# The diagonal of each expert slot made by VectorE instead of ScalarE

### What is the reference?

```python
# h = rmsnorm(x, norm2_g); q = h @ wq; scores against two key sets, top 16 of each, top 16 of the sums
gates = jax.nn.softmax(sc.astype(jnp.float32), axis=-1)
...
act = jax.nn.gelu(jnp.einsum('td,thkd->thk', xb, u[ib]).astype(jnp.float32), approximate=False)
a = (act * gb).astype(xb.dtype)
return jnp.einsum('thk,thkd->td', a, v[ib])
```

### Which lines change?

VectorE makes the diagonal: one instruction multiplies the constant 0/1 pattern by the dot product after Gelu (a value per partition) and by the gate. ScalarE keeps Gelu alone. VectorE waits for Gelu of the same slot, for the gates at a head's first slot, and for TensorE's use of the diagonal buffer, in its own program order, right behind the dot product.

```diff
@@ VectorE, slot(n)
                 v.scalar_tensor_tensor(u[n % RING], u[n % RING], 1.0, h2[g], ALU.mult, ALU.mult,
                                        accum_out=dots[:, n:n + 1]).then_inc(S["dot"], 1)
+                k, at = divmod(n, TOPK)
+                dve.wait_ge(S["gelu"], n + 1)
+                if at == 0:
+                    dve.wait_ge(S["gates"], k + 1)
+                if n >= DIAGS:
+                    dve.wait_ge(S["vd"], n - DIAGS + 1)
+                v.scalar_tensor_tensor(diag[:, n % DIAGS], pair[:, 0:T], dots[:, n:n + 1],
+                                       gates[:, k, at:at + 1].broadcast_to([P, T]), ALU.mult, ALU.mult).then_inc(S["diag"], 1)
@@ ScalarE
             def slot(n):
-                k, at = divmod(n, TOPK)
                 act.wait_ge(S["dot"], n + 1)
-                s.step(f(dots[:, n:n + 1], dots[:, n:n + 1], ACT.Gelu))
-                if at == 0:
-                    act.wait_ge(S["gates"], k + 1)
-                s.step(f(wts[:, n % DIAGS:n % DIAGS + 1], gates[:, k, at:at + 1], ACT.Copy, scale=dots[:, n:n + 1]))
-                if n >= DIAGS:
-                    act.wait_ge(S["vd"], n - DIAGS + 1)
-                f(diag[:, n % DIAGS], pair[:, 0:T], ACT.Copy, scale=wts[:, n % DIAGS:n % DIAGS + 1]).then_inc(S["diag"], 1)
+                f(dots[:, n:n + 1], dots[:, n:n + 1], ACT.Gelu).then_inc(S["gelu"], 1)
```

More of the change, by code:

```diff
@@ L190, in build @@
         zsum = sb("zsum", [P, 2])
-        dots, wts = sb("dots", [P, NHK]), sb("wts", [P, DIAGS])
+        dots = sb("dots", [P, NHK])
         sumsq, xstat = sb("sumsq", [P, 4]), sb("xstat", [P, 4, 4])
@@ L236, in build @@
                                  "O osq oms ors on ON mixhg y x1 xsq xpr xms xrs xroot XT hT q_ps qn qT_ps qnT s_ps ss_sb "
-                                 "H2 h2 sx gx rows gates dot diag vd xf fin").split()}
+                                 "H2 h2 sx gx rows gates dot gelu diag vd xf fin").split()}
         act_steps, dve_steps = sem("act_steps"), sem("dve_steps")
```

### Where does the old version spend its time?

How to read it: one execution, slowest core, us unless ns; L and a number is a source line. 1 busy time by engine, 2 the same in 40 slices (tenths; PEclk the granted TensorE clock), 3 DMA queues, 4 the chain that set the end, 5 groups by cost and what they waited for, 6 DMA issues and landing times.

```text
span 602.7 us, 5569 instructions; the slowest of 8 cores (593.2 to 602.7 us)
## 1 busy us (share of the span) xinstructions
PE 458.4 (76%) x1790; PEld 168.8 (28%) x1790; DVE 339.3 (56%) x815; ACT 220.6 (37%) x587; POOL 152.9 (25%) x137
## 2 busy tenths in 40 slices
PE   3989999999868989989878682855666665666564
PEld 1433644546323323323433240310210120000000
DVE  1263276348468777868376585477456537543343
ACT  0234443123326563375435141533232432422222
POOL 0100201103322323433215241443232343233300
PEclk9989999999869979999888795776675595555555
DMA  7999871117999999999996999999999999999991
GB/s 229 312 319 322 277 279 35 36 41 250 310 338 301 333 341 331 342 339 333 341 321 209 319 339 302 347 360 314 340 337 340 340 332 341 337 339 335 332 334 32
DMA packets 26956, 175.65 MB, mean 291 GB/s; under 512 B 3952, under 2 KB 4080, under 8 KB 9136
## 3 DMA queue, kind: packets, MB, share of 16 engines
q0 software_dynamic: 18432, 134.23, 66.7%
q1 hardware_dynamic: 8496, 41.08, 20.7%
HBM read 174.77 MB, written 0.52 MB: 291 GB/s over the span
## 4 chain that ended last, share of the span: by engine, by line
DMA 40%; PE 29%; DVE 14%; ACT 10%; issue 3%; SPq 1%; POOL 0%; DVEq 0%; POOLq 0%; ACTq 0%
DMA pool<-peer_uv,rows 22%; DMA wq_a<-peer_uv,rows 12%; PE ps L1502 8%; PE ps L1219 4%; PE ps L1232 4%; DMA lb<-hg_lb_logits 3%; DVE pool L663 3%; DMA xblk<-xT 3%; PE ps L1465 3%; PE ps L1437 2%; DVE wq_a L663 2%; ACT diag L1021 1%; ACT wts L1018 1%; SPq L244 1%; ACT L1015 1%
## 5 line engine op out<-in xcount | busy, mean ns | idle before, releaser
L1502 PE MATMUL ps<-pool,diag 128*64 128x512 f32 x360 | 136.6, 843 | 75.5 <-ACT diag L1021 75.4
L362 POOL DMA_INDIRECT pool<-peer_uv,rows x90 | 98.9, 1099 | 199.7 <-PE ps L1502 195.4
L1015 ACT ACTIVATE dots<-dots 128x1 f32<-128x1 f32 x128 | 25.8, 202 | 200.7 <-DVE pool L663 129.8
L663 DVE SCALAR_TENSOR_TENSOR pool<-pool,xblk 128x1024 f32<-128x1024 f32 x45 | 55.2, 1227 | 66.5 <-DMA pool<-peer_uv,rows 66.4
L1502 PE MATMUL ps<-wq_a,diag 128*64 128x512 f32 x152 | 55.8, 822 | 43.1 <-ACT diag L1021 43.1
L1219 PE MATMUL ps<-wzi,xblk 128*128 128x512 f32 x128 | 64.8, 647 | 10.4 <-DMA wzi<-w_z 10.3
L663 DVE SCALAR_TENSOR_TENSOR pool<-pool,h 128x1024 f32<-128x1024 f32 x45 | 54.6, 1222 | 30.3 <-DMA pool<-peer_uv,rows 29.9
L1502 PEld LDWEIGHTS ps<-pool,diag 128*64 128x64 f32 x360 | 23.2, 169 | 165.9 <-ACT diag L1021 156.5
L362 POOL DMA_INDIRECT wq_a<-peer_uv,rows x37 | 43.1, 1166 | 91.7 <-PE ps L1502 74.7
L1232 PE MATMUL ps<-wzi,xblk 128*128 128x512 f32 x128 | 64.2, 639 | 0.0
L1021 ACT ACTIVATE diag<-tables,wts 128x64 f32<-128x64 f32 x128 | 44.5, 348 | 4.2
(11 more groups left out here) (247 smaller groups left out, 536.7 us busy)
## 6 DMA issues: line engine op xcount, KB each, us to landing
pool<-w_query SPq DMA_DIRECT2D x3, 2048.0 KB, 14.9
xblk<-xT SPq DMA_DIRECT2D x8, 512.0 KB, 6.2
wout<-x SPq DMA_DIRECT2D x8, 512.0 KB, 29.0
wout<-w_out SPq DMA_DIRECT2D x1, 4096.0 KB, 19.6
wzi<-w_query SPq DMA_DIRECT2D x2, 2048.0 KB, 14.8
wzi<-w_z SPq DMA_DIRECT2D x4, 512.0 KB, 10.2
wzi<-w_i SPq DMA_DIRECT2D x4, 512.0 KB, 15.2
pool<-w_q SPq DMA_DIRECT2D x1, 2048.0 KB, 24.3
```

The source lines that it names most:

```text
L362: pool.indirect_dma_start(rings[s % RING], None, a["peer_uv"], bass.IndirectOffsetOnAxis(ap=at, axis=0)).then_inc(uv_in[s % RING], 16)
L663: v.scalar_tensor_tensor(u[n % RING], u[n % RING], 1.0, h2[g], ALU.mult, ALU.mult, accum_out=dots[:, n:n + 1]).then_inc(S["dot"], 1)
L1015: s.step(f(dots[:, n:n + 1], dots[:, n:n + 1], ACT.Gelu))
L1502: done = mm(bank(B_ACC[g])[half * T:(half + 1) * T], diag[:, n % DIAGS], vr[n % RING][:, half * HW:(half + 1) * HW], start=(m == 0), stop= ...
```

### How fast was the old version?

| | |
|---|---|
| median of 3 runs | 604.38 us (602.94 to 615.04) |
| the profiled execution | 604.56 us, its span 602.7 us |
| TensorE busy | 458.4 us (76%) |
| VectorE busy | 339.3 us (56%) |
| ScalarE busy | 220.6 us (37%) |
| GpSimd busy | 152.9 us (25%) |
| DMA, mean rate over the span | 291 GB/s, 175.65 MB |
| chain that ended last | DMA 40%, TensorE 29%, VectorE 14%, ScalarE 10% |

### Faster or slower?

New time over old: 1.0245, so slower.

The change made the kernel slower: 619.89 us median of 5 runs (616.34 to 634.61), against 604.16 us (602.87 to 615.04) for the kernel before in the same comparison. The ratio is 1.0245, 95% interval 1.0215 to 1.0275, which is about 15 us. Some runs are slower as a whole (here 630.78 and 634.61 us after, with some cores at a lower clock than the others, and 615.04 us before), and the ratios leave such runs out. The profiled execution after has a span of 618.0 us.

A forecast was written before the change was run, and what follows sets the result against it. Where most slots run, gathers were taken to set the pace. Stops of 3.8 + 1.9 + 2 us, less about 2.5 for shortened links, less 0.4 at the end, gave plus 4.8 us: 609 us, range 602 to 617.

The forecast's parts named there:

- the gathers set the pace after the mixer: From 400 to 590 us DMA engines are 0.98 busy at 333 GB/s, so a slot's 1.05 MB takes 3.15 us.
- the shorter path: From dot product to diagonal in each slot; claimed not to show while several gathers wait in the queue.
- the end: After the last gather: ScalarE's 0.29 + 0.35 us becomes 0.2 us on VectorE, about 0.4 us gained.
- VectorE's instruction: The one instruction VectorE gains in each slot, estimated at 0.2 us.
- VectorE has the room: Per slot, VectorE can take one more instruction of 0.2 us and about 0.25 us of waiting for Gelu.
- the stop near 315 us: After the dot product at 315.31 us VectorE stands about 3.8 us, as Gelu follows a scaling that waits for TensorE.
- the stop behind the table load near 259 us: A 1.28 us table load at 258.76 us ahead of a Gelu holds back forget-gate work some 1.9 us.
- plus 2 for the others: The 2 us summed for all stops of VectorE besides those of 3.8 and 1.9 us.
- three such stops: Stops of VectorE for late Gelus before 310 us that may add 1 to 3 us each to the mixer chain.
- the dry stretch: From 310 to 320 us, where DMA has run dry, 0.58 busy.
- The shortened links: Eight links of 0.3 us on the mixer chain become shorter, taking about 2.5 us off.

### Why was the prediction wrong?

The forecast was 609 us (602 to 617) from a kernel at 604 us: slower by about 5 us. It came out slower by about 15 us (619.89 against 604.16 us). The direction and the mechanism were right, VectorE held up by Gelus that ScalarE reaches late, and the foretold loss was a third of the measured one.

**The main cause.** VectorE now waits in its own program for a Gelu that ScalarE does in another program order. At twelve of the 64 slots that are interleaved with the mixer, ScalarE first does table loads, exponentials and logarithms for the mixer, or waits for TensorE. VectorE stands there for 1 to 4 us beyond the usual 0.27 us, with work behind it that could go on (at slot 8 the window softmax, which began at once behind the dot product before the change and 3.5 to 3.8 us behind it after, on all eight cores). That makes the interleaved stretch longer, and the gathers, whose buffers come free later, lose transfers: 281 instead of 321 GB/s between 200 and 350 us. On a second chip the kernel before took 617.46 us; with all slots but those twelve in the new form it took 615.66 us (ratio 0.9969, interval 0.9946 to 0.9992), and with those twelve alone in the new form 626.93 to 637.57 us in four runs, 9.5 us over at the least.

**Right: the gathers set the pace after the mixer, and the shorter path doesn't show there.** With only slots 64 to 127 in the new form the time was 617.55 us against 617.46 us, although VectorE waited 27.9 us for Gelu in them. The small gain of the 116 slots, 0.3%, wasn't taken apart.

**Right: the end.** The forecast took 0.4 us from the last slot; from Gelu to the matmul it went from 0.96 to 0.57 us.

**Slightly off, without weight: VectorE's instruction.** It was put at 0.2 us and took 0.285 us, 36.5 us in all. "VectorE has the room" held: the same instruction added without the wait took the kernel to 617.93 us, a ratio of 1.0026 (0.9997 to 1.0055).

**Right: the stop near 315 us.** 3.8 us were foretold for the slot whose Gelu stands behind a scaling that waits for TensorE. After the change VectorE was idle 3.27 us there.

**Right: the stop behind the table load near 259 us.** 1.9 us of delay were foretold for the forget-gate work. It began 2.08 us after the function it needs had ended, instead of 0.03 us before the change, on every core.

**The step that failed: "plus 2 for the others".** The sum had 3.8 us and 1.9 us for the two stops just named, and 2 us for all others. That is little even by the forecast's own words, which gave three such stops ahead of the dry stretch 1 to 3 us each. The runs showed ten other stops, of 1.1 to 3.9 us beyond the usual (medians over the cores), eight of them ahead of the stop near 315 us. The four at slots 8 to 16, none of which was named, alone took the kernel from 616.83 to 624.05 us, and the eight later ones (the two named stops among them) took it to 623.26 us. What a stop adds isn't its length: the twelve come to 32 us and the loss to about 15 us, as VectorE had stood idle in part of that time before.

**Why the early stops cost time, though the transfers were at their limit.** The DMA engines were 0.99 busy in the kernel before from 150 to 300 us, which looks as though a late buffer wouldn't matter. But the chain of waits of its slowest core, followed back from the end, has no transfer in it between 183 and 322 us; it goes through TensorE, VectorE and ScalarE. The queue of gathers hides a stop for a while: after the change the dot product of slot 12 started 7.5 us late by the clock (median over cores), the gather for slot 16, issued about 12 us ahead of it, only 0.7 us late, and the gather for slot 20 already 7.7 us. The queue doesn't take all of the lateness away: it stays in the three programs, and the gathers pay when the queue has run out. Of the 9.8 us that the four early stops alone had made by slot 20, 5.9 us were left at slot 32. Near the end of the mixer, from 310 to 320 us, the DMA engines were only 0.58 busy before the change already, so no reserve was left there.

**The shortened links.** The forecast took 2.5 us off for eight links of 0.3 us on the chain. The 116 slots in the new form gave 1.9 us (0.31% of 617.46 us), in which these links, the longer occupancy of VectorE and the remaining waits are all summed up, so the term can't be judged by itself.

**TensorE's clock is not the main cause.** The slowest core after stood at a granted clock of 0.75 between 200 and 350 us, the slowest before at 0.92, and TensorE was busy 139.67 instead of 129.65 us there. But the changed kernel's run of 616.34 us had all its cores at mean clocks of 0.804 to 0.816 (mean 0.810), as the kernel before had 0.800 to 0.825 (mean 0.812), and its cores took 610.5 us in the mean instead of 598.2 us. So 12.3 us of the loss are there at the same clock.

**Open.** What the lower clock of some cores adds to these 12.3 us wasn't separated, and the delay that each of the twelve stops adds was read at slot 28 alone.

### What carries over to other kernels?

When a step moves from one engine to another, list for every place in the new engine's program what the old engine does ahead of the value that is now waited for. A wait is cheap where both engines come to it together and dear where the other is away on other work, and the second kind can be few: here giving 12 of 128 waits back took all of the loss away. Moving work to the engine with idle time helps only if its new wait doesn't hold back independent work behind it. Here the trace of the kernel before already showed nearly all of the places: at eleven of the twelve slots Gelu began 2.0 to 5.1 us later than the usual 1.26 us behind the dot product (medians over the cores); only slot 48 showed nothing. A few other slots looked the same, such as slot 18 with 2.4 us, and then made no stop of over 1 us on most cores. For each such place, read what stands behind the new wait and when that could start otherwise, as the delay is less than the wait where the engine would have stood idle anyway. A share of 0.99 for the DMA engines in one stretch doesn't mean that a lateness carried on to the next one is free.

### What did the runs show of the hardware?

A switch of ScalarE's function table cost 1.28 us and no more: at slot 8 of the changed kernel the load began at 186.47 us, right behind an exponential that ended at 186.45 us, and Gelu began at 187.76 us. The Trainium skill ("ScalarE: Activation LUTs", What ACT_TABLE_LOAD costs) puts a switch at about 1283 ns for the load and about 1380 ns more for a drain, 2.66 us in all. The load agrees with the trace and the drain doesn't show in it; the measurement decides. By the page's total, an estimate, the two switches in that visit would have held VectorE about 2.8 us longer than it stood.

The new instruction, with the dot product as a value per partition and the gate spread over 64 columns with stride 0, took 285 ns for 128x64, and with constants as operands 282 ns. The next VectorE instruction began about 0.20 us after it began (188.00 and 188.20 us), so the engine was held for less than the instruction's own duration.
